# First norm's sums two tiles ahead, first unit's values along the tiles, a later second weight load, modulation tiles in quarters

## What was changed

In the first norm the square of tile i+3 and the rstd of tile i+2 stand ahead of the affine of tile i (before: i+2 and i+1). The first unit's value groups 0 to 4 are placed as soon as their tiles are done, with a wait of their own. The first unit's weights are loaded once the fourth modulation tile has landed, the second unit's after the affine of tile 5. Each modulation tile is loaded in four transfers of 256 KB. Those of tiles 4 to 23 are issued one at a time behind a bank's sum: the even tiles behind banks 4 to 7 of the unit before their own, the odd ones behind its bank 8 and banks 0 to 2 of their own unit (those due in the first unit all behind its bank 8). Their matmuls stand two and three fifths into the unit (before: at its start and one fifth in).

```diff
--- before.py
+++ after.py
@@ -179,9 +179,11 @@
     for x in groups:
         if x[0] in ("q", "k"):
             last[x] = tiles_ready(*(q_pieces if x[0] == "q" else k_pieces)[x[2]])
-    out = [("sq", 0), ("sq", 1), ("mod", 0), ("rs", 0), ("mod", 1), ("mod", 2), ("mod", 3), ("cols", 0)]
+        elif x[0] == "v" and x[2] < 5:
+            last[x] = tiles_ready(1536 + 512 * x[2], 512)
+    out = [("sq", 0), ("sq", 1), ("mod", 0), ("rs", 0), ("mod", 1), ("sq", 2), ("rs", 1), ("mod", 2), ("mod", 3), ("cols", 0)]
     for i in range(11):
-        out += [("sq", i + 2), ("rs", i + 1), ("af", i)] + [("own",)] * (i == 2)
+        out += [("sq", i + 3), ("rs", i + 2), ("af", i)] + [("own",)] * (i == 2)
         if i > 0:
             out += [x for x in groups if last.get(x) == i - 1]
     return out + [x for x in groups if last.get(x) == 10] + [x for x in groups if x not in last]
@@ -196,7 +198,7 @@
     out = []
     for i in range(11, 16):
         out += q[i - 11:i - 10]
-        out += [("sq", i + 2)] * (i < 14) + [("rs", i + 1)] * (i < 15) + [("af", i)]
+        out += [("sq", i + 3)] * (i < 13) + [("rs", i + 2)] * (i < 14) + [("af", i)]
         out += k[i - 11:i - 10]
     return out + [("s", 1)] + v[:4] + k[5:] + v[4:]
 
@@ -585,7 +587,7 @@
         steps_u = spread(steps_u, job_steps(jobs.start, jobs.stop))
         k = len(steps_u) // 5
         for i in range(5):
-            ORDER += mods[i:i + 1] * (i < 4) + steps_u[i * k:(i + 1) * k if i < 4 else len(steps_u)]
+            ORDER += (mods[i - 2:i - 1] if 2 <= i < 4 else []) + steps_u[i * k:(i + 1) * k if i < 4 else len(steps_u)]
         if u == 11:
             ORDER += [("cols", idx) for idx in range(1, 4)]
     ORDER += [("V", 23, 8), ("xv", JOBS - 1), ("F", 7, 4), ("M", 7, 3), ("M", 7, 4)]
@@ -812,6 +814,9 @@
                 ps = mm.take(("v", u, i))
                 for w in mm.clear(("v", u, i)):
                     pe.wait_ge(*w)
+                if u == 0 and i < 5:
+                    for w in tile_done(tiles_ready(1536 + 512 * i, 512)):
+                        pe.wait_ge(*w)
                 for qi, (res, a) in enumerate(V_GROUPS[g][i]):
                     if (res, a) == EDGE:
                         for k in range(KC):
@@ -1905,19 +1910,28 @@
             pool.memset(ones_f[:], 1.0).then_inc(*ones_set.tick("ones"))
             pool.memset(epsc[:], D * EPS)
             pool.memset(epsl[:], EPS).then_inc(*ones_set.tick("epsl"))
-            def load_mod(i):
+            def load_mod(i, q):
+
                 l, ft = MODS[i]
-                if i >= 6:
+                if q == 0 and i >= 6:
                     pool.wait_ge(*mm.full.at(("mod",) + MODS[i - 2]))
-                elif i >= 4:
+                elif q == 0 and i >= 4:
                     pool.wait_ge(*mm.full.at(("mod",) + MODS[i - 4]))
                     for w in tile_done(15 if i == 4 else 12):
                         pool.wait_ge(*w)
                 wv = w_mod[l].rearrange("(k p) f -> p k f", p=128)
-                pool.dma_start(out=mod_stage(i)[:], in_=wv[:, :, ft * 512:(ft + 1) * 512]).then_inc(*mod_ld(i).tick(i))
-
+                pool.dma_start(out=mod_stage(i)[:, 2 * q:2 * q + 2, :], in_=wv[:, 2 * q:2 * q + 2, ft * 512:(ft + 1) * 512]).then_inc(
+                    *mod_ld(i).tick(i if q == 3 else (i, q)))
+
+            MOD_AT = {}
+            for i in range(4, 24):
+                u = MOD_UNIT[i]
+                for q in range(4):
+                    at = (u - 1, 4 + q) if i % 2 == 0 else (u - 1, 8) if q == 0 else (u, q - 1)
+                    MOD_AT.setdefault((0, 8) if at[0] == 0 else at, []).append((i, q))
             for i in range(4):
-                load_mod(i)
+                for q in range(4):
+                    load_mod(i, q)
             def load_unit(u):
                 slot, g = units[u]
                 if u >= 2:
@@ -1990,14 +2004,13 @@
                 out = sum_piece(slot, c)[:, j % 2 * 256:j % 2 * 256 + 256].rearrange("p (s q) -> p s q", s=2)
                 pool.tensor_tensor(out, tok, parts[1], ALU.add).then_inc(*p_sum.tick((u, j)))
 
+            pool.wait_ge(*mod_ld(3).at(3))
             load_unit(0)
-            load_unit(1)
             for step in ORDER:
                 if step[0] == "S":
                     sum_keys(step[1], step[2])
-                    if step[1:] == (0, 8):
-                        for i in range(4, 6):
-                            load_mod(i)
+                    for i, q in MOD_AT.get(step[1:], []):
+                        load_mod(i, q)
                     if step[2] == 0:
                         u = step[1]
                         if u == 1:
@@ -2014,8 +2027,10 @@
                 elif step[0] == "v":
                     if step[1] + 2 < 24 and step[2] == len(V_GROUPS[units[step[1]][1]]) - 1:
                         load_unit(step[1] + 2)
-                elif step[0] == "mod" and 4 <= step[1] < 22:
-                    load_mod(step[1] + 2)
+                elif step == ("af", 5):
+                    for w in tile_done(5):
+                        pool.wait_ge(*w)
+                    load_unit(1)
                 elif step[0] == "xs":
                     load_keys(step[1] + 2)
                 elif step[0] == "xv":
```

## The computation

```python
mod = jax.nn.silu(c) @ w_mod[i] + b_mod[i]            # w_mod: (2, 1024, 6144)
sh1, sc1, g1, sh2, sc2, g2 = jnp.split(mod[:, None, :], 6, axis=-1)
h = rms_norm(x, g_mix[i]) * (1 + sc1) + sh1
qkv = (h @ w_qkv).reshape(batch, n_tok, 3, 3, 8, 128)  # 3 groups, q/k/v, 8 heads
# per group: banded scores over the dilated tokens, softmax, values; the groups mixed by their lse
# sample tokens: the same against cache_kv_*
```

## The kernel as it stood

| | before |
|---|---|
| profiled execution | 2440.98 us |
| span of the slowest core | 2439.4 us (cores 2411.8 to 2439.4) |
| mean granted TensorE clock of that core | 0.967 |
| TensorE busy | 2184.9 us (90%) |
| TensorE busy in 0 to 200 us | 105.3 us |
| in 200 to 600 us | 358.6 us, clock 0.91 to 0.97 in stretches of 60 us |
| in 600 to 1000 us | 398.0 us, clock 1.00 |
| VectorE, ScalarE, GpSimd busy | 36%, 38%, 25% |
| DMA share by 60 us, 200 to 560 us | 0.95, 0.81, 0.76, 0.88, 0.70, 0.85 |
| DMA share in 600 to 1000 us | 0.45 to 0.49 |
| wst<-w_mod | 24 transfers of 1024 KB, 17.7 us each to landing |
| Kx<-ckT and Vx<-cv | 96 each of 128 KB, 3.7 and 4.1 us |

### Profiler output for the unedited kernel

How to read it: one execution, slowest core, us unless ns; L and a number is a source line. 1 busy time by engine, 2 the same in 40 slices (tenths; PEclk the granted TensorE clock), 3 DMA queues, 4 the chain that set the end, 5 groups by cost and what they waited for, 6 DMA issues and landing times.

```text
span 2439.4 us, 49968 instructions; the slowest of 8 cores (2411.8 to 2439.4 us)
## 1 busy us (share of the span) xinstructions
PE 2184.9 (90%) x18299; PEld 1267.8 (52%) x18299; DVE 888.8 (36%) x1493; ACT 936.7 (38%) x1945; POOL 621.1 (25%) x862
## 2 busy tenths in 40 slices
PE   1588989899999999958999999999869799999996
PEld 0256666576677677623444444445536344444443
DVE  0752323333444434435221122136437522212212
ACT  1653434344445444426321233136457533121211
POOL 0013434344443444420111211131142111121102
PEclk9889999999999999969999999999989999999998
DMA  9637878876544545381575356356596156626723
GB/s 166 192 68 114 141 119 135 128 125 109 102 84 79 97 88 99 67 163 53 70 100 81 53 70 94 53 75 127 87 147 105 47 69 88 92 42 101 124 57 106
DMA packets 280587, 238.87 MB, mean 98 GB/s; under 512 B 50336, under 2 KB 251552, under 8 KB 280352
## 3 DMA queue, kind: packets, MB, share of 16 engines
q0 software_dynamic: 190816, 151.38, 45.1%
q1 hardware_dynamic: 89536, 84.30, 11.7%
HBM read 345.45 MB, written 41.54 MB: 159 GB/s over the span
## 4 chain that ended last, share of the span: by engine, by line
PE 76%; DMA 9%; DVE 4%; ACT 4%; issue 4%; POOL 1%; SPq 1%; DVEq 0%; ACTq 0%; POOLq 0%
PE ps_b L1006 25%; PE ps_b L1029 12%; PE ps_b L823 10%; PE ps_b L792 8%; PE ps_b L777 6%; DMA Vx<-cv 3%; PE ps_b L1053 3%; PE ps_b L1073 2%; DMA x_edge<-xT 2%; PE ps_b L871 2%; DMA Kx<-ckT 2%; PE ps_b L845 1%; DMA koutT<-kst 1%; PE ps_b L1105 1%; ACT hF L1385 1%
## 5 line engine op out<-in xcount | busy, mean ns | idle before, releaser
L1006 PE MATMUL ps_b<-hF,wg 128*128 128x512 bf16 x1408 | 332.5, 379 | 1.9 <-ACT hF L1385 1.8
L1006 PE MATMUL ps_b<-hF,wu 128*128 128x512 bf16 x1408 | 332.6, 379 | 0.0
L1029 PE MATMUL ps_b<-aT,wd 128*128 128x512 bf16 x1408 | 306.9, 379 | 0.0
L792 PE MATMUL ps_b<-hT,wq 128*128 128x512 bf16 (+2 forms) x1216 | 279.0, 375 | 13.2 <-DVE KT L1570 9.8
L1729 DVE TENSOR_TENSOR aT<-gsb,ps_b 128x512 bf16<-128x512 f32 x176 | 120.9, 687 | 454.3 <-PE ps_b L1006 426.5
L823 PE MATMUL ps_b<-wq,hT 128*128 128x128 bf16 x4416 | 284.5, 223 | 0.0
L1590 DVE TENSOR_TENSOR Pb<-Pf,Eb 128x512 bf16<-128x512 f32 x192 | 136.0, 709 | 370.1 <-ACT Pf L1253 290.3
L823 PEld LDWEIGHTS ps_b<-wq,hT 128*128 128x128 bf16 x4416 | 269.0, 126 | 0.4
L1403 ACT ACTIVATE gsb<-ps_b 128x512 f32<-128x512 f32 x176 | 105.0, 597 | 373.0 <-PE ps_b L1006 372.9
L1006 PEld LDWEIGHTS ps_b<-hF,wu 128*128 128x128 bf16 x1408 | 137.7, 98 | 166.2
L777 PE MATMUL ps_b<-hT,wq 128*128 128x512 bf16 (+1 forms) x960 | 198.4, 352 | 25.3 <-DVE hT L1542 20.4
(11 more groups left out here) (243 smaller groups left out, 2845.0 us busy)
## 6 DMA issues: line engine op xcount, KB each, us to landing
wst<-w_mod POOLq DMA_DIRECT2D x24, 1024.0 KB, 17.7
wg<-w_gate POOLq DMA_DIRECT2D x44, 512.0 KB, 5.7
wu<-w_up POOLq DMA_DIRECT2D x44, 512.0 KB, 8.0
wd<-w_down POOLq DMA_DIRECT2D x32, 704.0 KB, 7.1
wq<-wqkv POOLq DMA_DIRECT2D x24, 768.0 KB, 9.1
Kx<-ckT POOLq DMA_DIRECT2D x96, 128.0 KB, 3.7
Vx<-cv POOLq DMA_DIRECT2D x96, 128.0 KB, 4.1
koutT<-kst SPq DMA_DIRECT2D x40, 256.0 KB, 3.2
```

What stands on the lines that cost most here:

```text
L792: ins = pe.matmul(ps[:, :n], wq[b][:, k, 128:256], hT[:, k, t0:t0 + n], start=(k == 0), stop=(k == KC - 1))
L1006: ins = pe.matmul(ps[:], wt[:, k, j % 2 * 128:j % 2 * 128 + 128], hcols(hF, p)[:, k, :], start=(k == 0), stop=(k == KC - 1))
L1029: ins = pe.matmul(ps[:], wd[q % 2][:, j, :], aT[:, j, p % 2 * 512:p % 2 * 512 + 512], start=(j == 0), stop=(j == NJ - 1))
```

## Measured

New time over old: 0.9918, so faster.

The changed kernel took 2421.21 us (median of five runs, 2416.97 to 2425.01) against 2449.66 us; the ratio is 0.9918 with a 95% interval of 0.9895 to 0.994. The ratio stands for some 2441 us before, so that the change took off 20 us, half of the forecast 41.

What follows compares the result with a forecast made beforehand. TensorE bounds the kernel from 600 us on; the change acts before, where it is often unfed. 14 (first norm) + 22 (waits) + 5 (clock) = 41 us off about 2445 gives 2404 us, range 2380 to 2434.

Steps and rivals of the forecast that it cites:

- the first norm: Stage at 66 to 145 us, where VectorE feeds TensorE: predicted 14 us gained.
- the forecast 41: Total predicted gain in us: 14 first norm, 22 waits and 5 clock in units 1 to 10.
- Units 1 to 10: 200 to 600 us: TensorE idle 41 us, 31 waiting for Kx, wst, Vx; modulation quarters and later matmuls remove 22.
- 5 us of clock: Units 1 to 10: granted clock 0.94 to 0.97 against 1.00 later; fewer stalls give 5 us back.
- Sums two tiles ahead take those gaps away: about 10 us: First norm: earlier sums remove VectorE's waits for the cast and rstd, about 10 us of 63 us for eleven tiles.
- some 3 us: First norm: first affine now behind the square of tile 3, which may land some microseconds after tile 2.
- The value matmuls move into idle time; some 7 us go: First norm: value matmuls, 9.1 us behind the last tile, move into TensorE's idle time, saving some 7 us.
- The later weights: First norm: the later second weight load frees 0.75 MB of transfer around the first affine; no separate time given.
- The other side: 200 to 600 us: smaller transfers and ScalarE stalls cost 15 us more than gaps give, 2460 us; slower 0.03.
- ScalarE's stop for tile 15: First norm, part of the other side: ScalarE waits for tile 15 ahead of the affine of tile 12.

## Afterwards

### Why the prediction was right in direction and too large

The main cause of the measured 20 us (ratio 0.9918) is the handling of the modulation tiles: their loads in quarters at new places, and their matmuls later in the unit. With this put back alone the kernel took 2444.08 us, a ratio of 1.0008 to the kernel before. In the traces the stretch from unit 1 to unit 12 fell from 451.2 to 431.0 us on the mean of the cores, 20.2 us. The step that failed is the first norm: it was to give 14 us and took 6.0 us away, and these 20 us are nearly all that the measured gain lacks of the forecast 41.

- **Units 1 to 10, forecast 22 us of waits and 5 us of clock, together 27; measured 20.2 in the two profiled executions, 25.3 against the kernel with this part alone put back.** The mechanism held: key and value tiles queued behind 1 MB transfers. On the mean of the cores TensorE's waits in 200 to 600 us fell from 11.1 to 0.1 us for Kx and from 9.1 to 4.9 for Vx; those for wst stayed (5.6 and 6.3 us). Together that is 14.5 us, less than the 22 of the forecast, which was taken from the slowest core: it had 30.7 us of these waits, the mean core 25.9. The granted clock of the cores in 182 to 600 us rose from 0.96 or 0.97 to 0.98 or 0.99; 0.02 of the 376 to 388 us busy there is about 8 us, an estimate from these rows. (The forecast took 0.94 for its lowest stretch before; 200 to 260 us had 0.91.) With 1 MB transfers at the new places, each where now the first quarter is issued, the stretch took 444.0 us, so about half of the gain belongs to the places and half to the quarters. The page "DMA: Bandwidth & Descriptors" of the Trainium skill, section "Bandwidth", advises transfers of at least 1 MiB for at least 75% of peak. The trace agrees that quarters use the transfer engines less well: their share in 182 to 600 us was 0.79 to 0.81 with quarters and 0.73 to 0.75 with whole transfers, for nearly the same bytes (130 to 134 against 128 to 131 GB/s). For the time the measurement decides the other way, 431.0 us with quarters against 444.0.
- **"Sums two tiles ahead take those gaps away: about 10 us": wrong, 0 us.** The gap was read rightly, as a wait for an rstd whose sum stands behind matmuls. What failed is that a longer lead would remove it. One step of the list places a tile's sum on TensorE, its rstd on ScalarE and its multiply on VectorE, so the longer lead moved all three: the multiply still stands right behind the rstd of its own tile, and that tile's sum right behind the matmuls of k. With the first unit's values behind its other projections, a pair of tiles took 12.4, 12.2 and 12.9 us two tiles ahead and 12.7, 11.9 and 13.2 us one tile ahead; VectorE's wait for rstd was 1.38 us in both and in the kernel before, and in all three, on every core, the rstd of each of these pairs waited 0.26 to 1.53 us for its sum. At the ends the lead costs. The first affine stands behind one more square, for which the forecast left some 3 us (14 out of 10 and 7): it cost 3.8 us. Later the square of tile 15 waited 9.73 us for its load instead of 1.29. Together unit 1 came 7.0 us later with two tiles ahead than with one (173.9 against 166.9 us).
- **"The value matmuls move into idle time; some 7 us go": wrong in sign.** TensorE was idle, but a value group there (1.95 us) stands ahead of the next tile's sum, and ScalarE must copy it out: the copies wait for k and v and hold up the next square and rstd. So a pair of tiles takes 15.4 to 16.0 us instead of 12.2 to 12.9 with the values behind the other projections; over the last three pairs that is 9.4 us (46.9 against 37.5 us), about as much as the 9.1 us that the values took behind the tiles. With the values put back alone unit 1 came at 173.9 us instead of 182.1. With only ScalarE's copies moved behind the next tile a pair took 13.6 to 14.5 us, so about half of the cost is ScalarE's queue and half the matmuls on TensorE. The page "PSUM — Partial Sum Buffer" of the Trainium skill, section "Engine vs sequencer instructions", calls ScalarE's queue strict FIFO; the trace agrees: after the value copy that had waited 2.92 us for TensorE, the square of a tile follows at once and shows no wait for its own load. A second price is 4.9 us of wait for the bias table, whose load SyncE now issues behind the first store of values.
- **The later weights, named as 0.75 MB freed and given no figure in the sum: worth 8 to 13 us.** In fact both units' weights, 1.5 MB, come later. With both loaded at the start the kernel took 2431.98 us (ratio 0.997 against 0.9918), the first affine came at 68.6 us instead of 56.5 and unit 1 at 190.3 instead of 182.1. With the four first modulation tiles in whole transfers the first affine came at 57.3 us, so it is the weights and not the quarters.
- **The sum.** At unit 1: late weights with the changed modulation loads -9.2 us (176.1 to 166.9), sums two tiles ahead +7.0, values along the tiles +8.2, together +6.0; then -20.2 in the units. The mean span of the profiled executions fell by 13.8 us (2425.8 to 2412.0), the slowest core's, which sets the time, by 17.9 us; over repeated executions the mean span fell by some 20 us (2430 to 2410.3). That the total came out with the right sign although the first norm went the other way is owed to the modulation tiles and to the later weights, which had no figure.
- **The other side,** a loss through the load of the transfer engines, did not come: their share in 182 to 600 us was 0.76 to 0.79 before and 0.79 to 0.81 after, by core. ScalarE's stop for tile 15 did come, as was named there (8.60 us against 1.58).

The gap of the first norm in the kernel before, on TensorE and ScalarE; VectorE's multiply follows at 112.13 us:

```profile
107.28 2.67 PE L792 MATMUL ps_b<-hT,wq 128*128 128x512 bf16 x8
109.78 1.91 PE L759 MATMUL ps_b<-sq,ones_b 128*128 128x256 bf16 x16
107.58 0.60 ACT L1213 ACTIVATE QT<-ps_b 128x512 bf16<-128x512 f32 x1 [3.65 <-PE ps_b L777]
108.08 1.90 ACT L1181 ACTIVATE sq<-x_edge 128x2048 bf16<-128x2048 f32 x1
110.97 0.47 ACT L1172 ACTIVATE rstd<-ps_b,epsc 128x256 f32<-128x256 f32 x1 [1.00 <-PE ps_b L759]
```

Open: how much of the 8.2 us of the values is the bias table alone was not run by itself; nor were quarters issued back to back, which would tell the size of the transfers from their spreading. That the stretch was 5 us longer than before with the modulation tiles put back is explained only in part, by the spread of single executions.

### What to carry to other kernels

Small, urgent loads that share a queue with large ones gain from the large ones being cut and spread, even where the total of bytes stays and each piece is less efficient. Before filling an engine's idle time with moved work, follow that work to every engine that has a part in it: an in-order engine that must drain its result takes the wait into everything behind it, and the moved work itself stands ahead of whatever its engine does next. A lead of one more step removes a gap only if the waiting instruction stays where it is while the work that it waits for moves ahead; look at what stands ahead of that work in its own engine's order.

### What the runs showed of the hardware

A transfer of 256 KB of w_mod took 7.1 us from issue to landing (median). One of 1 MB took 17.7 us at its old places and 11.0 us at the new ones, so the place matters too. In 220 to 600 us the longest landing of a Kx tile was 12.7 to 17.7 us, by core, in the kernel before and 9.2 to 14.0 in the changed one, although the median rose (4.4 to 5.8 us before, 5.2 to 6.5 after): TensorE's waits went with the longest landings, not with the median. GpSimd spent 0.74 us on issuing 256 KB and 0.91 us on 1 MB. Its busy time rose by 45 us (621.1 to 666.5 us), about what 96 issues cost more than 24, and in 200 to 600 us TensorE had no wait for GpSimd. Two weight tiles of 0.75 MB each, issued right behind the first 4 MB on GpSimd's queue, delayed the first norm by 12.1 us (68.6 against 56.5 us at the first affine), although the x tiles that it waited for came on another queue. In the first 50 us of both the kernel before and the changed one the 16 DMA engines were busy all the time (share 1.0).
